# Two model stacks in one kernel: level products that alternate between two sides of the TensorE array, wider masked copies, another order in the expert routing, and norms that work on two tiles

## The diff under test

- In the mixers and in GLA, the level products use bank pairs (6, 7) and (4, 5) in turn, so they wait for the copy of two levels ago. Products of the two groups of heads alternate. In the mixers the groups lie on rows 0 to 63 and 64 to 127 of the array; in GLA every product takes all 128 rows.
- The masked copy of a level is one instruction for each group over both blocks of tokens, no longer two.
- In the mixer, modulation chunk 4 stands ahead of the gates, and chunk 5 mostly behind the levels; the later chunks move too, and their weights are ordered to match. Unit z0 projects into bank 2 and z1 into bank 0, and retention scores take banks 7 and 2 in turn.
- In the routing, pick is made as soon as the slot is known. TensorE waits for the overflow flag alone before its branch, and the usual arm (gathered experts) comes first.
- The first projection unit after a norm runs over the input tiles in its outer loop. In GLA the small z projection shares this loop.
- In the four norms of the second stack that end in a residual, ScalarE squares straight from PSUM and applies the gain as it copies; VectorE then multiplies and adds two tiles at a time. One table load per norm is taken out.
- The output leaves in four transfers, not one.

```diff
-        beside = {("in", l, "tok"): 4, ("in", l, "rg"): 5, ("in", l, "z1"): 6, ("out", l, 1): 7, ("gate_up", l, 0, 0): 8,
-                  ("gate_up", l, 0, 1): 9, ("gate_up", l, 0, 2): 10, ("gate_up", l, 0, 3): 11}
+        beside = {("in", l, "bc"): 4, ("in", l, "tok"): 5, ("in", l, "rg"): 6, ("in", l, "z1"): 7, ("out", l, 1): 8,
+                  ("gate_up", l, 0, 0): 9, ("gate_up", l, 0, 1): 10, ("gate_up", l, 0, 2): 11}
...
+        def level_pair(n):
+            return (6, 7) if n % 2 == 0 else (4, 5)
...
-            return banks[ROT["mix"][UNITS.index(u) % 2]]
+            return banks[{"z0": 2, "z1": 0}.get(u, ROT["mix"][UNITS.index(u) % 2])]
...
-                for m in range(m0, min(m0 + 2, tiles)):
+                ms, ks = range(m0, min(m0 + 2, tiles)), range(nk)
+                for m, k in [(m, k) for m in ms for k in ks] if norm is None else [(m, k) for k in ks for m in ms]:
                     width = min(P, ncols - m * P)
-                    for k in range(nk):
-                        if norm is not None and m == m0:
-                            pe.wait_ge(*at("h", norm, k))
-                        ins = pe.matmul(bank[0:width, (m - m0) * T:(m - m0 + 1) * T], w[:, k, m * P:m * P + width],
-                                        rhs[:, k, :], start=(k == 0), stop=(k == nk - 1))
+                    if norm is None:
+                        start = k == 0
+                    else:
+                        start = k == 0 and m == m0
+                        pe.wait_ge(*at("h", norm, k))
+                    ins = pe.matmul(bank[0:width, (m - m0) * T:(m - m0 + 1) * T], w[:, k, m * P:m * P + width], rhs[:, k, :],
+                                    start=start, stop=(k == nk - 1), skip_group_check=norm is not None)
...
             def level_products(lv, n, pair):
+
                 lhs, rhs = (lv.k, lv.q) if n < 0 else (lv.both_t(n), lv.both_t(n))
-                for g, members, blocks in lv.of(n):
-                    i = pair[g]
-                    if n >= 0:
-                        pe.wait_ge(*at("level_placed", lv.tag, n - 1, g))
-                    at_ = 0
-                    for b in blocks:
-                        t0 = P if n == 7 else b * P
-                        for m in members:
-                            tile, row, rows = lv.heads[m]
-                            ins = pe.matmul(banks[i][:, at_:at_ + P], lhs[row:row + rows, tile, b * P:b * P + P],
-                                            rhs[row:row + rows, tile, t0:t0 + P], start=True, stop=True)
-                            at_ += P
-                    ins.then_inc(*PE.tick(("level", lv.tag, n, g)))
+                groups = lv.of(n)
+                if n >= 1:
+                    for g, _, _ in lv.of(n - 2):
+                        pe.wait_ge(*at("level_placed", lv.tag, n - 2, g))
+                t0 = [P if n == 7 else b * P for b in range(2)]
+                count = len(groups[0][1]) * len(groups[0][2])
+                for i in range(count):
+                    for g, members, blocks in groups:
+                        b, m = blocks[i // len(members)], members[i % len(members)]
+                        tile, row, rows = lv.heads[m]
+                        ins = pe.matmul(banks[pair(n)[g]][:, i * P:(i + 1) * P], lhs[row:row + rows, tile, b * P:b * P + P],
+                                        rhs[row:row + rows, tile, t0[b]:t0[b] + P], start=True, stop=True)
+                        if i == count - 1:
+                            ins.then_inc(*PE.tick(("level", lv.tag, n, g)))
...
+                    if u == "z0":
+                        pe.wait_ge(*at("decayed", l, RET_HEADS - 1))
+                    elif n >= 2:
+                        pe.wait_ge(*at("in_free", l, "hg" if u == "z1" else UNITS[n - 2]))
...
                 project(4)
-                project()
                 level(-1)
                 project()
                 level(0)
-                project()
-                project()
+                project(2)
                 level(1)
                 project()
                 level(2)
+                project()
                 turned()
-                project()
                 level(3)
                 project()
...
+                pe.wait_ge(*at("h_tok", l))
                 pe.wait_ge(*at("pick", l))
+                group_rows(0, 0, banks[6])
+                pe.wait_ge(*at("slot", l))
                 send(0, banks[5])
-                group_rows(0, 0, banks[6])
                 group_rows(0, 1, misc)
...
-                pe.wait_ge(*at("slot", l))
-                pe.wait_ge(*at("h_tok", l))
+                pe.wait_ge(*at("overflow", l))
                 flag = pe.value_load(overflow[0:1, 0:1])
                 top = PE_ARM
                 n0, up, down = PE.n, GATE_UP.n, DOWN.n
-                with pe.If(flag > 0):
+                norm = NORM_OF["moe", l] + 1
+
+                def arm_ends():
+
+                    pe.sem_inc(PE.sem, n0 + top - PE.n)
+                    PE.n = n0 + top
+                    PE.mark(("experts", l))
+                    mean_square(norm, range(KT), banks[2])
+
+                with pe.If(flag < 1):
+                    gathered_experts(l)
+                    pe.wait_ge(*PE.now())
+                    arm_ends()
...
+                    for m in range(2):
+                        last = pe.matmul(banks[0][:, m * T:(m + 1) * T], first[:, k, m * P:(m + 1) * P], h[:, k, :],
+                                         start=(k == 0 and m == 0), stop=(k == KT - 1), skip_group_check=True)
+                last.then_inc(*PE.tick(("gla_in", 0)))
...
-                    for at_, b in enumerate(blocks):
-                        cols = P if n == 7 else b * T
-                        dst = lv.scores[:, m0:m0 + step * (count - 1) + 1:step, cols:cols + P]
-                        width = count * P
-                        data = banks[pair[g]][:, at_ * width:(at_ + 1) * width].rearrange("p (n t) -> p n t", t=P)
-                        events = [("level_placed", lv.tag, n, g)] * (b == blocks[-1])
-                        if n == 7:
-                            copy(dst, data, *events)
-                        else:
-                            vec.wait_ge(*at("level_zero", lv.tag))
-                            prev()
-                            vec.copy_predicated(dst, mask.unsqueeze(1).broadcast_to([P, count, P]), data).then_inc(
-                                *V.tick(*events))
+                    some = lv.scores[:, m0:m0 + step * (count - 1) + 1:step, :]
+                    event = ("level_placed", lv.tag, n, g)
+                    if n == 7:
+                        data = banks[pair(n)[g]][:, 0:count * P].rearrange("p (n t) -> p n t", t=P)
+                        copy(some[:, :, P:T], data, event)
+                        continue
+                    vec.wait_ge(*at("level_zero", lv.tag))
+                    if len(blocks) == 2:
+                        dst = some.rearrange("p n (b t) -> p b n t", t=P)[:, 0:3:2, :, :]
+                        where_ = mask.unsqueeze(1).unsqueeze(1).broadcast_to([P, 2, count, P])
+                        data = banks[pair(n)[g]][:, :].rearrange("p (b n t) -> p b n t", b=2, t=P)
+                    else:
+                        dst = some[:, :, blocks[0] * T:blocks[0] * T + P]
+                        where_ = mask.unsqueeze(1).broadcast_to([P, count, P])
+                        data = banks[pair(n)[g]][:, 0:count * P].rearrange("p (n t) -> p n t", t=P)
+                    prev()
+                    vec.copy_predicated(dst, where_, data).then_inc(*V.tick(event))
...
+                chunk(4)
                 gates()
-                levels = leveled_scores(lv, (6, 7))
+                if l == 0:
+                    vec.wait_ge(s_later, 16)
+                levels = leveled_scores(lv, level_pair)
                 next(levels)
-                chunk(4, (0,))
                 taps("bc")
                 next(levels)
                 steps()
                 next(levels)
                 decays()
                 next(levels)
-                chunk(4, (1, 2))
                 next(levels)
                 cols8()
                 taps("xs0")
                 next(levels)
-                chunk(4, (3,))
                 next(levels)
                 next(levels)
-                chunk(5)
-                taps("xs1")
+                chunk(5, (0,))
                 for _ in levels:
                     pass
+                chunk(5, (1,))
+                taps("xs1")
                 masked_scores()
+                chunk(5, (2, 3))
...
-                for b in range(2):
-                    ts(mo.pick[:, b, :], slots, mo.slot[:, b, :], None, ALU.is_equal, None, *[("pick", l)] * b)
...
                 reduce(mo.slot[:, :, :], mo.rank[:, :, :], ALU.add)
+                for b in range(2):
+                    ts(mo.pick[:, b, :], col("slot_no", 0, N_SLOTS), mo.slot[:, b, :], None, ALU.is_equal, None,
```

(117 more changed lines are left out.)

49 lines of the change are left out of this document (25 added, 24 removed).

## The program it belongs to

```python
def chunked_linear_recurrence(q, k, v, log_a, chunk):
    ...
        scores = jnp.einsum('bcthk,bcshk,bctshk->bchts', q, k, decay)   # one decay per key channel
    ...
def first_block(...):
    for layer in range(2):
        mod = silu(c) @ w_ada[layer] + b_ada[layer]        # 6 x 1024 modulations of a layer
        h = rmsnorm(x, norm_mix_g[layer]) * (1.0 + sc_mix) + sh_mix
        x = x + g_mix * token_mixer(h, ...)                # SSD, HGRN and retention heads
        h = rmsnorm(x, norm_ffn_g[layer]) * (1.0 + sc_ffn) + sh_ffn
        x = x + g_ffn * hierarchical_moe(h, ...)           # top 2 of 8 experts in one of 4 groups
    return rmsnorm(x, final_norm_g)
def second_block(...):
    for i in range(2):
        h = rmsnorm(x, g0) * (1.0 + sc_m) + sh_m
        y = rglru_mixer(h, ...) if i == 0 else gla_mixer(h, ...)
        x = x + gt_m * rmsnorm(y, g1)
        h = rmsnorm(x, g2) * (1.0 + sc_f) + sh_f
        x = x + gt_f * rmsnorm(conv_ffn(h, ...), g3)
    return x
```

## The kernel as it stood

| | before |
|---|---|
| median of 3 runs | 1816.22 us (1811.48 to 1817.03) |
| profiled execution: its own time | 1814.21 us |
| profiled execution: span | 1812.4 us |
| TensorE matmul busy | 1686.4 us (93%) |
| TensorE weight load busy | 1153.6 us (64%) |
| VectorE busy | 783.1 us (43%) |
| ScalarE busy | 428.0 us (24%) |
| mean granted TensorE clock | 0.964 |
| DMA | 446.31 MB, mean 246 GB/s |

### Profiler output for the unedited kernel

How to read it: one execution, slowest core, us unless ns; L and a number is a source line. 1 busy time by engine, 2 the same in 40 slices (tenths; PEclk the granted TensorE clock), 3 DMA queues, 4 the chain that set the end, 5 groups by cost and what they waited for, 6 DMA issues and landing times. The chain is left out here.

```text
span 1812.4 us, 18993 instructions
## 1 busy us (share of the span) xinstructions
PE 1686.4 (93%) x7420; PEld 1153.6 (64%) x7420; DVE 783.1 (43%) x1542; ACT 428.0 (24%) x680; POOL 20.1 (1%) x23
## 2 busy tenths in 40 slices
PE   4999879999989998899999898899998999899996
PEld 3767733333367677333333587688886768688885
DVE  5866442233137664332331348476642452333302
ACT  3234211111142343111110452322202222322200
POOL 0000000000000000000000000000000000000000
PEclk8999979999999998899999899999999999899998
DMA  9556539999942655499999355477674223243340
GB/s 401 210 219 268 209 138 389 420 421 421 421 178 93 255 232 209 181 396 419 422 421 423 150 209 214 180 303 311 271 302 182 93 93 139 77 155 140 105 150 24
DMA packets 54096, 446.31 MB, mean 246 GB/s; under 512 B 6256, under 2 KB 6256, under 8 KB 6384
## 3 DMA queue, kind: packets, MB, share of 16 engines
q1 hardware_dynamic: 54000, 445.00, 61.5%
HBM read 443.93 MB, written 1.05 MB: 246 GB/s over the span
## 5 line engine op out<-in xcount | busy, mean ns | idle before, releaser
L436 PE MATMUL bank<-normed,weight_ring 128*128 128x256 f32 x1664 | 365.8, 383 | 7.4 <-ACT normed L1816 7.4
L436 PEld LDWEIGHTS bank<-normed,weight_ring 128*128 128x128 f32 x1664 | 318.7, 192 | 54.7 <-DVE normed L1180 8.9
L798 PE MATMUL bank<-weight_ring,arena 128*64 128x512 f32 x1024 | 244.3, 601 | 1.7 <-DVE arena L1188 1.7
L1217 DVE SCALAR_TENSOR_TENSOR weight_ring<-weight_ring,parameter_table 128x1024 f32<-128x1024 f32 x192 | 237.1, 1280 | 17.7 <-DMA weight_ring<-weights 17.7
L1820 ACT ACTIVATE arena<-bank 128x512 f32<-128x512 f32 (+1 forms) x144 | 82.6, 574 | 671.3 <-PE bank L1137 146.8
L1188 DVE COPY arena<-bank 128x512 f32<-128x512 f32 (+3 forms) x136 | 78.9, 580 | 330.7 <-PE bank L721 102.2
L1816 ACT ACTIVATE arena<-bank,parameter_table 128x256 f32<-128x256 f32 (+1 forms) x182 | 101.6, 558 | 421.7 <-PE bank L436 198.2
L1180 DVE SCALAR_TENSOR_TENSOR arena<-bank,parameter_table,arena 128x255 f32<-128x255 f32 (+2 forms) x236 | 113.7, 482 | 181.3 <-ACT arena L1816 174.3
L499 PE MATMUL bank<-normed,weight_ring 128*128 128x256 f32 (+1 forms) x736 | 177.1, 398 | 14.6 <-ACT normed L1816 10.1
L499 PEld LDWEIGHTS bank<-normed,weight_ring 128*128 128x128 f32 (+1 forms) x736 | 140.1, 194 | 45.0 <-DVE normed L1180 10.9
L1137 PE MATMUL bank<-arena,weight_ring 128*128 128x256 f32 x704 | 154.2, 379 | 0.0
(11 more groups left out here) (153 smaller groups left out, 1410.5 us busy)
## 6 DMA issues: line engine op xcount, KB each, us to landing
weight_ring<-weights SPq DMA_DIRECT2D x310, 1024.0 KB, 10.0
weight_ring<-weights SPq DMA_DIRECT2D x43, 2048.0 KB, 9.2
weight_ring<-weights SPq DMA_DIRECT2D x16, 1408.0 KB, 6.4
parameter_table<-table SPq DMA_DIRECT2D x1, 3679.0 KB, 28.7
residual<-x_t SPq DMA_DIRECT2D x1, 1024.0 KB, 14.1
y_t<-residual SPq DMA_DIRECT2D x1, 1024.0 KB, 3.9
parameter_table<-table SPq DMA_DIRECT2D x1, 727.5 KB, 4.2
weight_ring<-weights SPq DMA_DIRECT2D x2, 32.0 KB, 20.4
```

The source lines that it names most:

```text
L436: ins = pe.matmul(bank[0:width, (m - m0) * T:(m - m0 + 1) * T], w[:, k, m * P:m * P + width], rhs[:, k, :], start=(k == 0), stop=(k == nk ...
L798: ins = pe.matmul(bank[64 * j:64 * j + 64, :], mo.gath[:, half, k, rows:rows + 64], wv[:, 2 * kk + j, :], start=(k == 0), stop=(k == KT - 1))
L1217: vec.scalar_tensor_tensor(out=w, in0=w, scalar=col("one"), in1=row, op0=ALU.mult, op1=ALU.mult, accum_out=mods[:, 4 * j + m:4 * j + m + 1 ...
```

## Timing with the edit

New time over old: 0.9718, so faster.

The changed kernel took 1765.31 us (median of 4 runs, 1764.25 to 1765.52), the kernel before 1816.01 us on the same chip. The ratio is 0.9718, with a 95% interval of 0.9695 to 0.9741. That is 51 us faster. The profiled execution of the changed kernel took 1764.25 us with a span of 1762.5 us, against 1812.4 us before.

A forecast was written before the change was run, and what follows sets the result against it. It took TensorE, busy 93% of the span, to bound the kernel. Its terms were summed to 34 to 38 us saved, discounted to 32 us, for 1784 us with a range of 1766 to 1802 us.

The forecast's parts named there:

- the products overlap on the two row halves: Mixers' level products: both array sides working at once save 0.5 to 0.6 us a level, about 8 us in all.
- the gaps of the levels: Mixers' levels: a second bank pair closes gaps; waits for masked copies sum to 7.5 us, of which 5 are taken.
- the routing: Before the first gather in each of two layers: making pick earlier saves 3 us each, 6 us.
- the discount: Sum of 34 to 38 us cut to 32, since VectorE's later chunks may open new waits in the mixer's tail.
- the gap at z0: Mixers: another bank for z0 takes away 2.3 us in each, about 4 us.
- experts give some back: Expert stages: DMA moves 422 GB/s at share 1.0, so part of an earlier start could be given back; no size.
- the norms: Four norms: paired multiplies and adds, and squares from PSUM, give about 10 us.
- the output: End of the kernel: splitting the output gives 1 us.
- running over the input tiles first: Projections at six norms: the outer loop over input tiles gives 2 to 4 us.

## Looking back

### Why the prediction was wrong

The forecast was 1784 us with a range of 1766 to 1802 us, and the kernel took 1765.31 us: the direction was right, the gain of 51 us was over half as large again as the 32 us forecast, and the time fell 0.7 us outside the range. The main cause of the gain is that TensorE, which bounds this kernel, works less and stands still less in the two mixers and in the routing ahead of the experts. There 41.8 of the 49.9 us of span were saved, 20.1 of them in the nine levels of each mixer. Three steps of the forecast failed: it priced the gaps between the levels by a part of their length alone, it left TensorE's own way through the branch out of the routing, and it took a discount in the mixers' tails where the change saved time. Its terms as written also add up to 36 to 38 us, not 34 to 38, and its own prices for the four norms (7.9 us less 5 to 5.8, and 0.6 more, for each) give 11 to 14 us, not 10.

**Right: the products overlap on the two row halves.** I took 0.5 to 0.6 us for a level, and 1.64 us became 1.09, which is 8.8 us in 16 levels where I took 8. With the alternation alone taken back, the levels took 3.84 us more in each mixer and the kernel 1772.92 us, though its one profiled execution took 1763.16 us and so shows the cost in the levels and not in the whole. The Trainium skill, "TensorEngine Tiling (Array Packing)", section "Key Properties", says that tiles can load weights and multiply in parallel. The trace agrees in part: the two halves gave 1.5 times the rate, not twice.

**Wrong by size: the gaps of the levels.** I took 5 us for both mixers, from the waits for masked copies. The levels gave 20.1 us, 11.3 more than the shorter products. The step left out what can follow a gap: TensorE then runs for some microseconds at the lower of its two clocks. The view by windows shows it for the kernel before; the columns are length, busy us of TensorE, weight loads, VectorE, ScalarE and GpSimd, then the granted clock, DMA share and GB/s.

```profile
95.60:97.00 1.40, 1.40 (x4) 1.17 (x4) 1.23 (x4) 0.00 (x0) 0.00 (x0) 0.50 0.55 82
97.00:99.00 2.00, 2.00 (x7) 1.61 (x6) 1.60 (x5) 0.00 (x0) 0.00 (x0) 0.62 0.84 336
```

Behind its gap of 2.28 us the granted clock was 0.50 (1.2 GHz), and the half unit there (16 records of the input projection) took 5.13 us where it takes 3.72. In the kernel after, behind its gap of 1.62 us, it stayed at the full 2.4 GHz:

```profile
85.20:90.00 4.80, 4.79 (x34) 3.98 (x34) 4.01 (x8) 0.00 (x0) 0.00 (x0) 1.00 0.01 3
```

In the first mixer three gaps of 3.39 us became one of 1.62 us; two half units gave back 1.61 and 1.41 us, and a level 0.8 us. With 4.4 us of shorter products, and 0.4 us in the last half level, which is as short with the alternation taken back, this makes the 10.4 us of the first mixer. The banks and the place of the chunks are both needed: with one bank pair alone put back the levels took 7.1 to 7.3 us more in each mixer (1777.14 us), and with the modulation chunks alone put back between the levels 8.5 us more (1779.37 us), 5.3 of these for banks that levels now share with the SSD scores.

**Wrong by size: the routing.** I took 6 us in two layers for the early pick, the matrix by which TensorE gathers tokens, and the whole stretch gave 12.6. The 7.45 and 6.83 us ahead of the first product that uses pick had two owners. One is pick, written behind seven small operations of VectorE (1.6 us) and a branch, which alone held VectorE for 3.55 us in the first layer and 1.03 in the second. The other is TensorE's own way into the arm. With the arms alone back in their old order it began 4.5 and 4.4 us after the overflow flag, not 1.8, and the routing took 3.2 and 5.7 us more (1768.48 us). With pick alone put back behind the branch it took 3.7 and 2.8 us more (1769.39 us). A third part, that TensorE now waits for the flag and no longer for the slots 2.2 us later, no run took back. The second layer's wait had "issue" as its releaser in the list of waits of the kernel before; I had read that list and priced only VectorE's side. Behind the shorter gap the products up to the end of the routing took 5.94 and 5.87 us, not 6.77 and 7.16, at a granted clock of 0.66 and not 0.58 in the first layer. Some 0.9 us more in each layer came ahead of that gap: five small products of two records each stood 0.43 us apart before, at a clock of 0.50, and 0.23 us apart now, at 0.87 and 0.83. The same gap of 2.6 us stands before them in both kernels, and with pick alone put back they were 0.43 us apart in the first layer and 0.22 in the second, so the cause of this part stays open.

**Wrong in sign: the discount.** I took 2 to 6 us off because VectorE's later modulation chunks might open waits in the mixers' tails. The tails became 4.05 and 3.73 us shorter: 2.26 us is the gap at z0, a unit of the projection, which went with its other bank as forecast, and a wait of 1.4 us for squares in the output norm went too. VectorE had stood 2.18 and 2.25 us for chunk weights just ahead of it in the kernel before. I had not counted that; no run took the order of the weights back by itself, so this cause is likely and not shown.

**Right in kind: experts give some back.** The discount's other half came true in the second layer, where the experts took 4.7 us more. DMA ran at 421 GB/s with a share of 1.01 from 900 us on, and a load of TensorE waited for weights. The product for one of the last pairs of experts then stood longer. The timeline of TensorE after the change:

```profile
940.81 0.14 PEld L812 LDWEIGHTS bank<-weight_ring,arena 128*64 128x64 f32 x2 [0.32 <-DMA weight_ring<-weights]
...
945.94 5.29 PE L835 MATMUL bank<-weight_ring,arena 128*64 128x512 f32 x16 [2.86 <-issue]
```

It waited 2.86 us, for which the profile names no other engine, and then ran at a granted clock of 0.68, so that 3.65 us of work took 5.29. In the profile of the kernel without alternation the gathers began 6.9 us later, the same experts took 272.14 us (272.20 before the change), and the stage ended only 2.1 us later. The loss does not follow the start alone. Experts that began 35.4 us earlier than before the change (without alternation) or 33.1 us (arms in the old order) lost nothing, and those that began 42.2 us earlier lost 4.7 us; but with pick put back (33.8 us earlier) 1.9 us were lost, and with one bank pair (26.5 us earlier) 2.8 us. That weights are the cause rests on the load's wait and the DMA share; it was not tried with weights made smaller, and is not shown.

**Nearly right: the norms.** I took 10 us for four norms, 1 us for the output, and 2 to 4 us for running over the input tiles first behind six norms. The last four stages, which hold the four norms, the output and four of those six, gave 11.1 us; the first projections of the mixers, which hold the other two, gave 1.3. No run tells the outer loop from the rest. The multiplies and adds of eight tiles fell from 7.84 to 5.82 us, and a wide one took 0.69 us, at the upper end of the 0.59 to 0.70 us that I had taken from a mean over several shapes. In the norm behind the first FFN 1.1 us of that was given back: the last squares now cover two tiles, and from their start to the inverse root it is 2.91 us, not 1.82. The last stage gave the most, 4.64 us, with 3.8 us of it behind the last inverse root, since its transfers start after each pair of tiles.

### What to carry to other kernels

Price a gap of the engine that bounds the kernel by its length and by the clock behind it, where that falls: read the same instruction group before and after a gap, and take the difference as part of the gap's cost. Where a wait has two owners that end close together, such as data and a branch, each alone looks worth little or everything; change both, and put the arm that usually runs where no jump leads to it. Ahead of a stage in which DMA has a share of 1.0, an earlier start can come back in part as a wait; here it was none to 4.7 us of some 26 to 42 us.

### What the runs showed of the hardware

- Products of 64 rows by 128 columns, float32, ran 1.5 times as fast when row halves took turns: 16 records in 1.09 us against 1.64 us. That is 68 ns a record, and 103 ns in the grouped order. The Trainium skill, "TensorE: Matmul & The Clock Gate", section "LDWEIGHTS (loading the stationary operand)", gives columns / 1.2 ns for a weight load, 107 ns for 128 columns; the grouped order lies near that, and the alternating order below it, as if loads of the two halves overlapped. But the half units took 228 ns for a record of 256 columns, so an estimate of 114 ns for 128 columns of product lies as near, and no run here tells loads from products; the profile gives a single load 187 ns in both orders.
- A gap of 2.28 us left TensorE at a granted clock of 0.50; TensorE had been busy for 2.40 of the 4.60 us ahead of the slow half unit. One of 1.62 us in the changed kernel did not, nor did one of 2.39 us with the chunks put back (granted clock 1.00 behind it). In the kernel with one bank pair, a gap of 1.60 us was followed by a half unit of 5.11 us. So the length of the gap alone does not tell.
- A masked copy of 128x512 took 0.73 us on VectorE by itself and 1.60 us for two; one of 128x256 took 0.44 us by itself and four took 2.11 us.
- With the arm that runs behind the other, TensorE's first product came 4.5 and 4.4 us after the flag. With that arm first it came after 1.8 us, and pick was then the last thing to come, so its way into the near arm took 1.8 us at most.
